# A one-layer transformer step with a mixture of experts: the first eight expert tiles asked for in the order in which their homes come free, zeroing on ScalarE, and an earlier bias split

### What is the reference?

```
z = rmsnorm(x) @ w_in                       # queries, keys, values, gates of two branches
mix = (sigmoid(gA) * A @ w_o_fox + sigmoid(gB) * B @ w_o_mla) @ w_out
x = x + mix
x = x + cross_attend(rmsnorm(x), memory K, V)          # 4 heads, 256 memory rows
h = rmsnorm(x)
x = x + moe(h)                              # top 4 of 32 experts
y = rmsnorm(x)

def moe(h):
    logits = h @ w_router + b_router
    weights, experts = softmax of the top 4
    per expert: gate, up = split(h @ w_gu[e] + b_gu[e])        # 1024 x 2048
                y += weight * (((clip(up) + 1) * swish(min(gate, 7))) @ w_down[e] + b_down[e])
```

### What does the change do?

- Homes and order. `HOME_AT` is permuted; SP asks for tile 0 inside `stream`, ahead of `cm` 4, once `xv` is multiplied; then tiles 1 to 5, each when its home is free; then the two of turn 1, of expert 1 by a constant and no longer by `order`. `to_middle` leaves expert 1 where it is.
- GpSimd splits the bias at the beginning of the gates, ahead of the two memory outputs; its staging piece `bmid` moves from `low` to the fox keys' buffer.
- The four clears go from VectorE to ScalarE, as activations with scale 0 of a broadcast piece of the identity, behind `x_low`; VectorE waits for `cleared` later.
- `x3n` moves out of `rest` into three buffers; the squares' unused output goes to the buffer of `g_final`, whose load then waits for them. ScalarE waits for `bias_moved` and for `full(("lg", 2))` at new places.

```
@@ -102,7 +102,7 @@
     e = np.arange(NE)
-    put("to_middle", np.tile(np.where(e > 0, NE / 2 - 1.5 + e / 64 - e, 0).astype(np.float32), (P, 1)))
+    put("to_middle", np.tile(np.where(e > 1, NE / 2 - 1.5 + e / 64 - e, 0).astype(np.float32), (P, 1)))
     put("neg8", np.concatenate([-8 * np.eye(64, dtype=np.float32)] * 2, 0))
@@ -232,7 +232,7 @@
 
-        x3n = qlf[:, 0:3072].rearrange("p (t n) -> p t n", t=NT)
+        x3n = [foxf[:, 0:D], mlaf[:, 0:D], hT[:, :, :].rearrange("p k t -> p (k t)")[:, 0:D]]
         fqf = fqT[:, :, :].rearrange("p g t -> p (g t)")
@@ -263,7 +263,7 @@
         bstage = att[0:NE, 1536:2560]
-        bmid = low[0:NE, 5120:5632].bitcast(BF16)
+        bmid = fkf[0:NE, 0:512].bitcast(BF16)
 
@@ -456,7 +457,7 @@
 
-        HOME_AT = [SLOT * n for n in (2, 4, 6, 0, 8, 10, 14, 12)]
+        HOME_AT = [SLOT * n for n in (12, 2, 8, 4, 10, 6, 0, 14)]
 
@@ -1284,42 +1285,47 @@
                 sp.dma_start(xr[:, t, :], src).then_inc(x_loaded[t], 16)
+            w_gu = d["w_gu"][0].rearrange("e (c p j) n -> e c p j n", p=P, j=2)
+            w_down = d["w_down"][0].rearrange("e (c p j) n -> e c p j n", p=P, j=4)
+
+            def load_tile(expert, turn, c):
+                src = w_gu[expert, c, :, :, :] if c < 4 else w_down[expert, c - 4, :, :, :]
+                sp.dma_start(expert_tile(turn, c), src).then_inc(home_loaded[home(turn, c)], 16)
+
             for n, (key, parts) in enumerate(stream):
+                if key == ("cm", 4):
+                    sp.wait_ge(full(("xv", 1, 1)), count(("xv", 1, 1)))
+                    load_tile(0, 0, 0)
                 if n >= NRING:
...
                     sp.dma_start(dst(slot(key)), src).then_inc(ring_loaded[slot(key)], 16)
-            w_gu = d["w_gu"][0].rearrange("e (c p j) n -> e c p j n", p=P, j=2)
-            w_down = d["w_down"][0].rearrange("e (c p j) n -> e c p j n", p=P, j=4)
-
-            def load_tile(expert, turn, c):
-                src = w_gu[expert, c, :, :, :] if c < 4 else w_down[expert, c - 4, :, :, :]
-                sp.dma_start(expert_tile(turn, c), src).then_inc(home_loaded[home(turn, c)], 16)
-
             def expert_at(turn):
...
 
-            for c in range(4):
-                if c == 3:
-                    sp.wait_ge(bias_moved, 96)
-                    sp.wait_ge(full(("cT", NB - 1)), count(("cT", NB - 1)))
-                    for half in range(2):
-                        load_tile(0, 0, 4 + half)
-                for n in range(2):
-                    g = last_group[stream[NPRE - NRING + (2 * c + 2 + n) % NRING][0]]
+            def slots_free(*keys):
+                for key in keys:
+                    g = last_group[key]
                     sp.wait_ge(bank_full[g % 8], g // 8 + 1)
-                load_tile(0, 0, c)
-
-            sp.wait_ge(table_ready, 1)
-            second = sp.value_load(order_i[0:1, 1:2], min_val=0, max_val=NE - 1)
+
+            slots_free(("cm", 2), ("cm", 3))
+            load_tile(0, 0, 1)
+            sp.wait_ge(full(("cS", NB - 1)), count(("cS", NB - 1)))
+            load_tile(0, 0, 2)
+            slots_free(("cm", 4), ("cm", 5))
+            load_tile(0, 0, 3)
+            sp.wait_ge(full(("cT", NB - 1)), count(("cT", NB - 1)))
+            load_tile(0, 0, 4)
+            slots_free(("cm", 6), ("cm", 7))
+            load_tile(0, 0, 5)
+            slots_free(("xo", 0), ("xo", 1))
+            load_tile(1, 1, 0)
             sp.wait_ge(fv_written, 32)
...
             sp.wait_ge(full(("lg", 2)), count(("lg", 2)))
-            load_tile(second, 1, 0)
-            sp.wait_ge(x_mid, NT)
-            sp.wait_ge(x_low, NT)
-            load_tile(second, 1, 1)
+            load_tile(1, 1, 1)
+            sp.wait_ge(table_ready, 1)
 
@@ -1387,11 +1393,6 @@
             pool.dma_start(xr[:, 2, :], d["x_sample"].rearrange("b q n -> (b q) n")).then_inc(x_again, 16)
-            for w, m, o in (("xk", mk, "p_mem_k"), ("xv", mv, "p_mem_v")):
-                pool.wait_ge(free((w, 1, 1)), count((w, 1, 1)))
-                pool.dma_start(out[o].rearrange("l b (t p) h n -> p (l b t) (h n)", p=P), m).then_inc(mk_written, 16)
-
-            pool.wait_ge(mix_ready, KD)
             pool.wait_ge(ckv_written, 32)
@@ -1412,6 +1413,10 @@
                 pool.wait_ge(bias_moved, 32 * c + 32)
+
+            for w, m, o in (("xk", mk, "p_mem_k"), ("xv", mv, "p_mem_v")):
+                pool.wait_ge(free((w, 1, 1)), count((w, 1, 1)))
+                pool.dma_start(out[o].rearrange("l b (t p) h n -> p (l b t) (h n)", p=P), m).then_inc(mk_written, 16)
 
@@ -1761,13 +1766,13 @@
                 dve.wait_ge(x_high, t + 1)
-                v.tensor_tensor(x3n[:, t, :], x3n[:, t, :], x3_high[t], ALU.subtract).then_inc(x_rest, 1)
+                v.tensor_tensor(x3n[t], x3n[t], x3_high[t], ALU.subtract).then_inc(x_rest, 1)
 
...
                     o = slice(512 * half, 512 * half + 512)
-                    last = v.tensor_tensor(x3b[2][t][half], x3n[:, t, o], x3b[1][t][half], ALU.subtract)
+                    last = v.tensor_tensor(x3b[2][t][half], x3n[t][:, o], x3b[1][t][half], ALU.subtract)
                 last.then_inc(x_low, 1)
@@ -1785,7 +1790,9 @@
             n2 = 2 * NT + 2
-            rms_rows(n2, 2, xr, x3n)
+            rms_rows(n2, 2, xr, None)
+            for t in range(2):
+                v.tensor_scalar(x3n[t], xr[:, t, :], rstd[:, n2 + t:n2 + t + 1], None, ALU.mult).then_inc(xn_ready, 1)
             for t in range(2):
@@ -1839,10 +1846,6 @@
             link(v.tensor_copy(identb, ident))
-            for zero in (yrest, yb[0], yb[1]):
-                link(v.memset(zero, 0.0))
-            v.memset(share, 0.0).then_inc(share_ready, 1)
-
             gate, up, turned, aTp, yp, rows = (psum[(groups["rank"] + i) % 8] for i in (1, 2, 3, 4, 5, 6))
@@ -1863,6 +1866,7 @@
             link(v.scalar_tensor_tensor(gslot, bc(first.unsqueeze(1), [P, NT, NE]), float(CAP), chosen, ALU.mult, ALU.mult))
+            dve.wait_ge(cleared, 4)
             v.nop().then_inc(y_rest, 1)
@@ -2204,10 +2208,12 @@
                 act.wait_ge(free(("xo", t, 1)), count(("xo", t, 1)))
-                squares(2 * NT + 2 + t, xr[:, t, :], junk=mlaf[:, 0:D])
+                act.wait_ge(sums_ready, 2)
+                squares(2 * NT + 2 + t, xr[:, t, :], junk=gfin)
 
...
             mem_out(0)
+            act.wait_ge(bias_moved, 96)
             pipeline(XUNITS, U_MEM, lambda i: mem_out(1) if i == 1 else None)
@@ -2226,11 +2232,11 @@
                 act.wait_ge(xn_ready, 2 * NT + 2 + t + 1)
-                a.copy(x3_high[t], x3n[:, t, :]).then_inc(x_high, 1)
+                a.copy(x3_high[t], x3n[t]).then_inc(x_high, 1)
 
...
                 act.wait_ge(x_rest, t + 1)
-                a.copy(x3_mid[t], x3n[:, t, :]).then_inc(x_mid, 1)
+                a.copy(x3_mid[t], x3n[t]).then_inc(x_mid, 1)
 
@@ -2240,13 +2246,22 @@
             act.wait_ge(rstd_ready, 1)
+            act.wait_ge(full(("lg", 2)), count(("lg", 2)))
             n2 = 2 * NT + 2
-            a.activation(x3n[:, 2, :], xr[:, 2, :], ACT.Copy, scale=rstd[:, n2 + 2:n2 + 3]).then_inc(xn_ready, 1)
+            a.activation(x3n[2], xr[:, 2, :], ACT.Copy, scale=rstd[:, n2 + 2:n2 + 3]).then_inc(xn_ready, 1)
             for t in range(NT):
...
 
+            act.wait_ge(x_low, 2)
+            for zero in (yrest, yb[0], yb[1], share):
+                n = zero.shape[1] // P
+                a.activation(zero.rearrange("p (n j) -> p n j", n=n), bc(ident[0:zero.shape[0], :].unsqueeze(1), [zero.shape[0], n, P]),
+                             ACT.Copy, scale=0.0).then_inc(cleared, 1)
+            act.wait_ge(cleared, 4)
+            a.nop().then_inc(share_ready, 1)
             act.wait_ge(sums_ready, 2)
+            act.wait_ge(square_sum, 3 * NT + 2)
             act.dma_start(gfin, bc(d["g_final"].unsqueeze(0), [P, D])).then_inc(gfin_loaded, 16)
```

More of the change, by code:

```diff
@@ L331, in build @@
         pick_ready = sem("pick_ready")
+        cleared = sem("cleared")
         table_ready = sem("table_ready")
```

### Where does the old version spend its time?

One profiled execution on the slowest core, in us unless ns is written; L12 is line 12 of the kernel. 1 busy time (PEld: TensorE's weight loads), 2 busy tenths in 40 slices (PEclk: granted clock), 3 DMA queues, 4 the chain that ended last, 5 costly groups with the idle time before them and its releaser, 6 DMA issues.

```text
span 1537.2 us, 21842 instructions
## 1 busy us (share of the span) xinstructions
PE 1463.4 (95%) x8240; PEld 718.2 (47%) x8241; DVE 554.5 (36%) x1231; ACT 313.5 (20%) x676; POOL 50.4 (3%) x56
## 2 busy tenths in 40 slices
PE   6998899999999898999999999999999999999994
PEld 4866677655688553333333333333333333333331
DVE  2245544100302456334343343343333433334234
ACT  1215555310001342111111111111111111111111
POOL 0000000000001600000000000000000000000001
PEclk9999999999999998999999999999999999999998
DMA  9411456832333259999999999999999999999993
GB/s 269 130 54 71 116 168 228 289 137 95 110 123 127 99 217 368 428 427 428 428 429 429 428 428 428 430 429 389 430 429 429 427 428 428 429 429 428 428 428 164
DMA packets 83037, 483.48 MB, mean 315 GB/s; under 512 B 18144, under 2 KB 46080, under 8 KB 56368
## 3 DMA queue, kind: packets, MB, share of 16 engines
q1 hardware_dynamic: 68800, 471.78, 75.1%
q0 software_dynamic: 3168, 9.11, 2.5%
q10 hardware_dynamic: 11024, 1.96, 0.7%
HBM read 475.16 MB, written 4.65 MB: 312 GB/s over the span
## 4 chain that ended last, share of the span: by engine, by line
PE 80%; DMA 14%; DVE 4%; issue 1%; ACT 1%; SPq 0%; ACTq 0%; DVEq 0%
PE bank L520 74%; DMA ring<-in_w_gu 13%; PE bank L1244 1%; PE bank L1169 1%; PE bank L665 1%; PE bank L534 0%; DVE small L1602 0%; PE bank L897 0%; DMA xr<-in_x_sample 0%; PE bank L676 0%; PE bank L790 0%; PE bank L1042 0%; DVE ring L1613 0%; DVE small L1603 0%; PE bank L938 0%
## 5 line engine op out<-in xcount | busy, mean ns | idle before, releaser
L520 PE MATMUL bank<-ring,hT 128*64 128x512 f32 (+3 forms) x3744 | 836.0, 562 | 14.1 <-DMA ring<-in_w_gu 12.9
L520 PEld LDWEIGHTS bank<-ring,hT 128*64 128x64 f32 (+1 forms) x3744 | 324.6, 146 | 440.7 <-issue 389.2
L1881 DVE SCALAR_TENSOR_TENSOR xr<-bank,probTs,xr 128x512 f32<-128x512 f32 x198 | 139.2, 745 | 231.1 <-PE bank L520 231.1
L520 PE MATMUL bank<-hT,ring 128*128 128x384 f32 x384 | 124.5, 486 | 1.3 <-DVE hT L1501 1.3
L2261 ACT ACTIVATE probTs<-hT 128x512 f32<-128x512 f32 x33 | 20.8, 631 | 440.7 <-DVE hT L1900 440.7
L1918 DVE TENSOR_TENSOR mlaT<-bank,foxT 128x512 f32<-128x512 f32 x33 | 22.8, 692 | 224.6 <-ACT foxT L2267 224.6
L520 PEld LDWEIGHTS bank<-hT,ring 128*128 128x128 f32 x384 | 72.7, 190 | 51.8 <-issue 1.7
L520 PE MATMUL bank<-foxT 64*128 64x512 bf16 x612 | 83.5, 379 | 3.0 <-DVE foxT L1921 3.0
L520 PE MATMUL bank<-ring 128*128 128x256 f32 (+6 forms) x332 | 62.6, 400 | 3.4 <-issue 3.4
L2267 ACT CAST foxT<-bank 128x512 bf16<-128x512 f32 x33 | 19.3, 586 | 215.7 <-PE bank L520 215.7
L520 PEld LDWEIGHTS bank<-foxT 64*128 64x128 bf16 x612 | 21.8, 94 | 83.5 <-issue 71.0
(11 more groups left out here) (326 smaller groups left out, 1264.8 us busy)
## 6 DMA issues: line engine op xcount, KB each, us to landing
ring<-in_w_gu SPq DMA_DIRECT2D x128, 2048.0 KB, 23.7
ring<-in_w_down SPq DMA_DIRECT2D x64, 2048.0 KB, 25.9
ring<-in_w_in SPq DMA_DIRECT2D x16, 1024.0 KB, 11.0
ring<-in_cache_fox_k SPq DMA_DIRECT2D x8, 1024.0 KB, 4.8
ring<-in_cache_fox_v SPq DMA_DIRECT2D x8, 1024.0 KB, 7.7
ring<-in_cache_mla_ckv SPq DMA_DIRECT2D x8, 512.0 KB, 5.6
ring<-in_w_out SPq DMA_DIRECT2D x4, 1024.0 KB, 5.1
ring<-in_cache_mem_k SPq DMA_DIRECT2D x8, 512.0 KB, 3.3
```

The costliest lines, as they stand in the source:

```text
L520: return pe.matmul(o, l, r, start=start, stop=stop, skip_group_check=True)
L1881: v.scalar_tensor_tensor(x, sums[i % 2][:, :], gate_e[:, i // 2, e], x, ALU.mult, ALU.add).then_inc(shares_added, 1)
```

### How long did it take before?

| | us |
|---|---|
| runs: median (lowest to highest of 3) | 1539.73 (1537.47 to 1541.36) |
| profiled execution: its own time | 1539.02 |
| profiled execution: span | 1537.2 |
| gates, TensorE without a gap | 290.89 to 373.7 |
| VectorE idle over the gates; then the norm of the memory rows | 279.3 to 340.74; to 346 |
| `mT` turned by TensorE | from 394.2 |
| `p_mem_k` written out by GpSimd | 431.26 |
| GpSimd's bias split | 489.88 to 535.5 |
| cross attention, prompt units | 511.1 to 525.3 |
| cross attention, samples | 526.2 to about 568 |
| block 0 of the experts: bias matmuls; its first tile's 16 matmuls | 594.52; 595.34 to 601.19 |
| expert blocks, 33 of them | 594.52 to 1516.0 |
| end: last sums, final norm, output | 1516.0 to 1537.2 |

### What happened to the run time?

About level: a run takes 0.35% less time than it did.

| | before | after |
|---|---|---|
| runs beside each other: median us (lowest to highest, 8 and 8 runs) | 1540.61 (1537.47 to 1544.14) | 1535.41 (1531.87 to 1538.3) |
| ratio (95%) | | 0.9965 (0.9953 to 0.9976) |
| profiled execution: own time; span | 1539.02; 1537.2 | 1536.23; 1534.4 |

The kernel became faster by 5.2 us, between 3.7 and 7.2 by the interval. That is 0.35%, just beyond the 0.3% (4.6 us) up to which the prediction counts a change as none, though the lower end of the interval is inside it. The forecast was a gain of 6.9 us and 1532.5; 1535.41 is 2.9 us above that and within the range, but nearer to two of the rivals (1535.8 and 1535.7). So the time alone tells nothing of the mechanism; the traces and the experiments have to. The two profiled executions differ by only 2.8 us.

A forecast was written before the change was run, and what follows sets the result against it. The prediction took the expert stage's DMA stream, and when it begins to run gapless, as the bound. Terms 3.2 + 3.3 + 0.4 = 6.9 us gave 1532.1 from the profiled execution, 1532.8 by the median; it took 1532.5, range 1529.5 to 1536.5.

The forecast's parts named there:

- part 2: Bias split on GpSimd moved from cross attention to the gates: VectorE's small operations no longer stall beside it, 3.3 us gained.
- What bounds the kernel: Expert stage: the DMA stream sets the end, and the moment it begins to run without a gap sets the stream.
- The transfer is hidden anyway: Rival, expert stage: TensorE, not the stream, sets the end, so only 3.7 us come: 1535.7; 9%.
- Part 1: Order of the first eight expert tiles: all in before block 0, queue empty for the ninth, 3.2 us gained.
- About 9 us after its issue: Expert stage: sign that (turn 2, 1), the last tile asked for during block 0, lands about 9 us after its request.
- VectorE's stalls are not GpSimd's: Rival, cross attention: something other than GpSimd stretches VectorE's operations, 3.6 us off the gain: 1535.8; 10%.
- Cost 0: Bias split at the gates: slack covers it and ScalarE's new wait for `bias_moved` at 511 us costs nothing.
- The shift is handed on whole to the logits and block 0: After 534 us TensorE runs its own work back to back, so cross attention's gain reaches block 0 undiminished.
- the clock as a rival: Rival, block 0's first tile: low clock misses it (1530.3; 10%) or a second such stretch falls on it (1534.7; 8%).
- Part 3: Zeroing before block 0 moved from VectorE to ScalarE: the table copy starts earlier, 0.4 us gained, bounds 0 and 0.5.
- Part 4: Moved buffers, `x3n` in three pieces and the squares' junk in `gfin`, same instructions and sizes: 0 us.
- The stream's pace: Slower rival, every block from turn 1 on: the homes' new sequence lengthens each tile, 0.063 us giving 1544.1; 4%.

The follow-up runs named there:

- Experiment 6: Kernel of experiment 4 with only half of every last `w_down` tile loaded from turn 1 on, 1 MB of 12.6 an expert not moved: 1519.96 us, ratio 0.9864.
- experiment 5: Kernel of experiment 4 with only the eighth tile, (turn 1, 1), asked for late again, behind `table_ready`, `x_mid` and `x_low`: 1535.96 us, ratio 0.9966.
- experiment 1: Kernel before the change with only the bias split moved to the gates, ScalarE waiting for it ahead of `mem_out(0)`: 1535.74 us, ratio 0.9967.
- experiment 4: Changed kernel with ScalarE's wait for `bias_moved` put ahead of `mem_out(0)` instead of behind it: 1533.28 us, ratio 0.9951.
- experiment 8: The kernel before the change, unaltered, run once more for a second trace: 1543.36 us, span 1541.5.
- Experiment 12: Kernel of experiment 4 with twenty added GpSimd operations on 32 x 1024 from 490 us on, result unused: 1542.68 us, ratio 1.0011.
- 10: Kernel of experiment 4 run once more, side by side with the changed kernel: 1533.5 us, ratio 0.9953.
- experiment 11: Kernel of experiment 4 with identity matmuls as filling in TensorE's idle time: 3 before the gather, 8 behind the turned rows; 1531.87 us, ratio 0.9945.
- Experiment 3: Changed kernel with the four clears back on VectorE: 1535.79 us, ratio 0.9969.
- experiment 7: Kernel of experiment 4 with longer filling by identity matmuls, 10, 10, 8 and 16 at four places between logits and block 0: 1534.88 us, ratio 0.9961.

### Why was the prediction right, and where it was not?

The time fell within the range, but not by every step being right: a part 2 that was sized 0.8 us too small stands against 2 us of losses that the prediction had put at nothing.

**What bounds the kernel: right.** Experiment 6 shows it from one side, 5 from the other. *The transfer is hidden anyway* falls with both.

**Part 1, 3.2 us: right.** Kernels with the new order have 903.35 to 904.29 us from block 0 to the last landing (902.7 and 902.9 with the filling), kernels without 906.57 to 906.80, and experiment 5 with its late eighth tile 907.62. (turn 2, 1) was worked out at 39.4 us after block 0's start; it landed at 39.8 and 39.3 in the two traces, before at 42.7 and 42.8. Two errors cancel in this, which is luck. The tenth tile landed 6.0 us behind the ninth (602.8 + 10.1 against 599.2 + 7.7), not 4.9. And the ninth was asked for 5.8 us after block 0's start and not 6.9, as block 0's first tile took 4.8 us in place of 5.85. "About 9 us after its issue" was wrong for the same reasons: (turn 2, 1) took 10.5 and 10.0. Likewise TensorE's first wait for a tile came at 931.9 and not "near 958"; it had no effect, as the 3.9 us at turn 15 show. The ninth tile, into an idle queue, took 7.6 to 7.9 us in every trace with the eighth one early. The Trainium skill's "DMA: Bandwidth & Descriptors" (section "Anatomy of one DMA — SWDGE (gpsimd) path") fits about 2.0 us plus bytes over 436 GB/s to transfers that GpSimd asks for. These tiles are asked for by SP, and the estimate of 6.8 us and so 4.0 us for this part, worked out from that fit, was not met.

**Part 2, 3.3 us: the mechanism right, the size too small, and one of its steps wrong.** With the table load in place and no other disturbance, M to the turned rows fell from 47.3 and 47.9 to 43.4, by 3.9 to 4.4 us. The order of the tiles has no share in this: experiments 1 and 4, with the same low stretch on the cross attention, are at 44.95 and 45.06. I had taken L1603 undisturbed as 0.28 us; it is 0.17, so 0.28 was itself a stall and the prompt's four units had 0.4 us more of it. And of L1727's stalls on the samples the trace showed one, where experiment 8 shows two. Experiment 12 brings the stalls back at will, so *VectorE's stalls are not GpSimd's* falls. The Trainium skill ("SBUF — State Buffer", section "SBUF: two separate sides") says that the port pair which VectorE and GpSimd share is locked for a whole instruction, and that the other one is fully blocked. The traces agree: L1727's 2.20 us end 0.2 us behind GpSimd's operation, and L1622 lengthens by up to 1.7 us beside operations of 2.0 us. Which of VectorE's operations are held up was seen for these forms alone.

The step that failed is **"Cost 0"** for ScalarE's wait for `bias_moved`. The prediction worked out when the semaphore would be met, and it was met long before. It left out what stands next to the wait: with the wait between the copies of `mem_out(0)` and the first exponential, the table load came only behind the first maximum (513.26), and with the wait ahead of the copies it was hidden. By what rule the load is placed, no run shows. It cost 1.1 to 1.2 us on the path, 1.7 by the times.

**"The shift is handed on whole to the logits and block 0" failed in size.** Of the 3.0 us at the turned rows 2.0 reach block 0, which starts at 593.4 and not 590.8: what should have kept its length grew from 37.3 and 38.5 us to 38.9. TensorE's granted clock falls three times between M and block 0 in most traces, and where a low stretch lies on work that TensorE must do, it costs. In both traces of the changed kernel the second one is 10.2 us long and begins 69.7 us after M, and so covers logits, gather and table matmul; in 4, 5, 6, 10 and 11 the one that lies there is 6.8. From the rows of tile 2 to the table matmul takes 12.2 to 12.4 us with the one, 11.4 to 11.6 with the other. Experiment 3, which also has the misplaced load, has the long one too: three of three traces, against none of the nine with the load in place. That the load's 1.1 us brings the stretch on is therefore likely, but no run changed the clock alone, so it is not shown. Nor does it always go well with the load in place: experiments 4 and 10 are one kernel, and from M to block 0 they take 83.2 and 80.5 us, since in 4 one more low stretch lies on the cross attention and the next one is longer. I had the clock as a rival only for block 0's first tile (4.8 us in the changed kernel; before, 5.85 in one trace and 4.84 in the other, so a gain there is scatter).

**Part 3, 0.4 us: not measurable**, within its bounds of 0 and 0.5. Experiment 3 shows why: with the table matmul at the low clock, the clears have time to end beside it. `bexp` was indeed no longer behind a clear, but the matmul was late instead.

**Part 4, 0, and the bias split at its new place: right.** The split took 49 us there, from 293.7 to 343.0, where "perhaps 60" was reckoned, and the gates to M took 219.1 us as before.

**Sum.** 3.2 + 3.3 + 0.4 were forecast. Measured by parts: stream 2.9 to 3.2, bias about 4.1 with its stalls gone, table load -1.1 to -1.2, clock about -1 (the rest of the way from the turned rows to block 0, and not measured by itself), zeroing 0, in all about 5, measured 5.2. With experiment 4's edit the whole came to 7.8 and 7.1 us (experiments 4 and 10), near the 7.3 of stream and bias without the load's cost. *The stream's pace*, the one rival on the slower side, is out: 100 us of experts read at 428 GB/s, before 429.

**The best version** is experiment 11: changed kernel, table load ahead of the wait, eleven filling matmuls. 1531.87, 8.7 us below the kernel before and 3.5 below the changed one; the filling's own share is within the scatter.

### What carries over to other kernels?

When a stream of large transfers sets the end, look at how many requests are still in the queue when the first home comes free, and reckon the gain at the last tile that is asked for there: one tile asked for 14 us later cost 3.6 us at the last landing, 900 us later. When you add a wait on ScalarE, ask not only when it is met but where the table load comes to stand; here it was hidden with the wait ahead of the copies, and not with the wait between them and the first exponential. When two traces differ, look first where the difference begins: of the shorter span of experiment 1 about half began ahead of all that was changed. And take the undisturbed time of an operation from a place where the suspected engine does nothing at all, not from the shortest of the disturbed ones.

### What did the runs show of the hardware?

- GpSimd's work on 32 rows stretched VectorE's products from SBUF to SBUF: 128 x 2 values took up to 1.38 us instead of 0.17, and 128 x 512 up to 2.43 instead of 0.69. Reductions and copies from PSUM (0.69 and 0.68 us) and reciprocals in SBUF (0.15) stayed as they were beside it.
- A 2 MB tile into an idle queue took 7.6 to 7.9 us, and a second one asked for 3.6 us later landed 6.0 us behind it (4.9 in the steady stream). GpSimd waited 11.9 us for a small transfer of the bias beside such a tile, in place of 6.3.
- A gap of 2.4 us in TensorE's work ahead of block 0 went with 1.0 us more for its first sixteen matmuls; with filling in the gap they took 3.63 us. Filling that also stood in front of real work (experiment 7) gained nothing.
